# A decoder layer's middle stretch: earlier slab splits, earlier group sums, a two-operation norm, and router work in one block

## The edit

The first half of the output matrix has its four slabs split at the end of the `pg` products and ahead of the first `pa`; two slabs of the second half are split around `pa` 3 and 5, with the rounding (`hi`) in front of the product's own steps and the remainder (`lo`) behind them. The sum over the attention groups starts after the first `pg` product rather than the third. The norm of a tile is two operations for each of its two results, straight from the unnormed row, rather than one shared and two for each. All transposes and logits of the router stand behind the last `wo` product.

```diff
-    between = {2: 0, 3: 1, 5: 2}
+    between = {0: 0, 2: 1, 4: 2}
     for ct in range(KD):
         zs_next(("pg", ct, pgn[ct // 4]))
         if ct in between:
             steps.append(("combine", between[ct]))
+        if ct == KD - 2:
+            split(won[0], 0, 1)
     for t in range(4):
         z(("yattT", t, None))
+    split(won[0], 2, 3)
     for ct in range(KD):
-        if ct < 4:
-            split(won[0], ct)
-        elif ct % 2 == 0:
-            split(won[1], ct // 2 - 2)
+        if ct in (3, 5):
+            steps.append(("hi", 4 * won[1] + ct // 2 - 1))
         z(("pa", ct, pan))
+        if ct in (3, 5):
+            steps.append(("lo", 4 * won[1] + ct // 2 - 1))
     steps.append(("mT", 0))
     split(won[1], 2, 3)
-    after_wo = {4: [("u2T", 0)], 5: [("lg", 0)], 6: [("u2T", 1)], 7: [("lg", 1), ("u2T", 2), ("lg", 2)]}
     for j in range(2 * NT):
         z(("wo", j, won[j % 2]))
-        steps.extend(after_wo.get(j, []))
-    steps.extend([("u2T", 3), ("lg", 3)])
+    for t in range(NT):
+        steps.extend([("u2T", t), ("lg", t)])
...
-            elif kind == "split":
+            elif kind in ("split", "hi"):
                 slab_hi(a)
...
                 if half:
-                    norm_rows(x1[:, t, :])
-                    scale_rows(u2[:, t, :], x1[:, t, :], mods[:, 2, :], mods[:, 1, :]).then_inc(u2_rdy, 1)
+                    row_stats(x1[:, t, :], lrs)
+                    normed(u2[:, t, :], x1[:, t, :], mods[:, 2, :], mods[:, 1, :]).then_inc(u2_rdy, 1)
                     dve.wait_ge(ln_alpha, 2)
-                    scale_rows(x1[:, t, :], x1[:, t, :], ln_g[:, :], ln_b[:, :]).then_inc(x1_rdy, 1)
+                    normed(x1[:, t, :], x1[:, t, :], ln_g[:, :], ln_b[:, :]).then_inc(x1_rdy, 1)
...
-        def norm_rows(v):
-            row_stats(v, lrs)
-            link(dve.tensor_scalar(v, v, bnag[:, 0:1], lrs, ALU.subtract, ALU.mult))
-
-        def scale_rows(o, v, g, b):
-            link(dve.tensor_tensor(o, v, g, ALU.mult))
-            return dve.tensor_tensor(o, o, b, ALU.add)
+        def normed(o, v, g, b):
+
+            link(dve.scalar_tensor_tensor(out=o, in0=v, scalar=bnag[:, 0:1], in1=g, op0=ALU.subtract, op1=ALU.mult))
+            return dve.scalar_tensor_tensor(out=o, in0=o, scalar=lrs, in1=b, op0=ALU.mult, op1=ALU.add)
...
-            elif kind == "split":
+            elif kind in ("split", "lo"):
                 slab_lo(a)
```

## The computation

```python
y_att = dilated_attention(qd, kd, vd, rel_bias)      # three groups, softmax-weighted sum
merged = sigmoid(ga) * (y_gla @ w_proj_gla) + sigmoid(gd) * (y_att @ w_proj_attn)
y = merged @ w_out
x = layer_norm(alpha * x + g1 * y, ln1_g, ln1_b)
u = x * (1.0 + sc2) + sh2
y = hier_moe(u, ...)        # router logits u @ w_rg, u @ w_re, then the experts
x = layer_norm(alpha * x + g2 * y, ln2_g, ln2_b)
```

## Baseline

| what | before |
|---|---|
| median of 3 runs | 1416.69 us (1415.6 to 1417.41) |
| profiled execution | 1417.01 us, span 1415.0 us |
| PE busy | 1316.2 us (93%) |
| DVE busy | 1023.0 us (72%) |
| ACT busy | 692.5 us (49%) |
| chain that ended last | PE 82%, DVE 10%, ACT 3% |

### One profiled run, no edit

How to read it: one execution, slowest core, us unless ns; L and a number is a source line. 1 busy time by engine, 2 the same in 40 slices (tenths; PEclk the granted TensorE clock), 3 DMA queues, 4 the chain that set the end, 5 groups by cost and what they waited for, 6 DMA issues and landing times.

```text
span 1415.0 us, 18135 instructions
## 1 busy us (share of the span) xinstructions
PE 1316.2 (93%) x6322; PEld 1061.0 (75%) x6322; DVE 1023.0 (72%) x1103; ACT 692.5 (49%) x846; POOL 368.1 (26%) x210
## 2 busy tenths in 40 slices
PE   3899899999999999999898899999999999999990
PEld 2577676667898898888677478888888888888870
DVE  6777657743443333436698879999999999999975
ACT  2422344434333433461221267777777777777750
POOL 0100000000000000000001315656666655566532
PEclk8899999999999999999998899999999999999995
DMA  9975311103203223252516589999999999999923
GB/s 349 370 293 202 119 60 60 45 16 119 75 16 111 69 75 119 75 182 89 208 64 237 233 314 367 370 373 370 372 367 365 367 378 374 371 375 366 365 86 121
DMA packets 72866, 314.43 MB, mean 222 GB/s; under 512 B 14898, under 2 KB 15058, under 8 KB 47984
## 3 DMA queue, kind: packets, MB, share of 16 engines
q1 hardware_dynamic: 57488, 283.36, 53.7%
q0 software_dynamic: 14752, 28.29, 6.6%
q10 hardware_dynamic: 576, 2.10, 0.4%
HBM read 313.58 MB, written 28.95 MB: 242 GB/s over the span
## 4 chain that ended last, share of the span: by engine, by line
PE 82%; DVE 10%; ACT 3%; SPq 2%; issue 2%; DMA 2%; DVEq 0%; ACTq 0%; POOLq 0%
PE ps L954 12%; PE ps L956 12%; PE ps L955 12%; PE ps L739 11%; PE ps L741 11%; PE ps L740 11%; PE ps L866 2%; PE ps L944 2%; PE ps L908 1%; DVE d_lo L1254 1%; PE ps L844 1%; PE ps L841 1%; PE ps L971 1%; SPq L485 1%; PE ps L878 1%
## 5 line engine op out<-in xcount | busy, mean ns | idle before, releaser
L1643 DVE TENSOR_TENSOR w_lo<-w_raw,w_hi 128x2048 fp32r<-128x2048 f32 x192 | 433.1, 2285 | 23.4 <-ACT w_hi L1165 23.4
L1165 ACT CAST w_hi<-w_raw 128x2048 fp32r<-128x2048 f32 x192 | 357.8, 1921 | 0.0
L673 POOL DMA_INDIRECT y_d<-yb,ui x32 | 169.6, 5299 | 156.5 <-DVE yb L1651 131.5
L954 PE MATMUL ps<-w_hi,xT_hi 128*128 128x512 f32 x512 | 206.5, 403 | 2.4 <-DVE xT_lo L1656 2.4
L956 PE MATMUL ps<-w_hi,xT_lo 128*128 128x512 f32 x512 | 200.8, 392 | 0.0
L955 PE MATMUL ps<-w_lo,xT_hi 128*128 128x512 f32 x512 | 200.7, 392 | 0.0
L1254 DVE TENSOR_TENSOR d_lo<-d_raw,d_hi 128x1024 fp32r<-128x1024 f32 x96 | 115.1, 1222 | 75.9 <-ACT d_hi L1027 74.9
L739 PE MATMUL ps<-uT_hi,d_hi 128*128 128x512 f32 x384 | 155.2, 404 | 0.0
L741 PE MATMUL ps<-uT_hi,d_lo 128*128 128x512 f32 x384 | 150.8, 393 | 0.0
L740 PE MATMUL ps<-uT_lo,d_hi 128*128 128x512 f32 x384 | 150.6, 392 | 0.0
L954 PEld LDWEIGHTS ps<-w_hi,xT_hi 128*128 128x128 f32 x512 | 97.1, 190 | 21.4 <-DVE xT_lo L1656 2.8
(11 more groups left out here) (314 smaller groups left out, 2197.3 us busy)
## 6 DMA issues: line engine op xcount, KB each, us to landing
w_raw<-in SPq DMA_DIRECT2D x192, 1024.0 KB, 7.3
d_raw<-in SPq DMA_DIRECT2D x96, 512.0 KB, 3.3
ada_buf<-in SPq DMA_DIRECT2D x8, 2048.0 KB, 9.4
ada_w<-in SPq DMA_DIRECT2D x8, 1024.0 KB, 14.0
att_d<-Og POOLq DMA_DIRECT2D x2, 1056.0 KB, 7.7
O<-att_d POOLq DMA_DIRECT2D x2, 1056.0 KB, 8.2
x_in<-in SPq DMA_DIRECT2D x1, 2048.0 KB, 13.7
brep_d<-bvec_d POOLq DMA_DIRECT2D x2, 1024.0 KB, 19.3
```

The costliest lines, as they stand in the source:

```text
L673: pool.indirect_dma_start(y_d, bass.IndirectOffsetOnAxis(ap=idxs[s], axis=0), yb[s][:, :], None, bounds_check=S - 1, oob_is_err=False, com ...
L954: pe.matmul(dst, a_hi[:, k, :], hi[:, w], start=(k == 0), stop=False)
L1165: act.copy(w_hi[n % NHI][:, :], w_raw[j][:, :]).then_inc(w_hi_rdy, 1)
L1643: dve.tensor_tensor(w_lo[j][:, :], w_raw[j][:, :], w_hi[n % NHI][:, :].bitcast(f32), ALU.subtract).then_inc(w_lo_rdy, 1)
```

## Forecast, written ahead of the run

VectorE, behind ScalarE's rounding, was taken as the bound. Output product 6.6 us earlier, norm 3.4 us and a 0.95 us wait saved, some given back by the router: 8.5 to 9 us gained, 1408 us, range 1404 to 1412.5.

## On the chip

Run time went down by 0.58%.

The changed kernel takes 1409.03 us (median of nine, 1404.96 to 1413.18), the kernel before beside it 1417.41 us: a ratio of 0.9942, 95% interval 0.9931 to 0.9953, by that ratio 8.2 us less. The profiled execution took 1408.84 us, its span 1406.8 us.

A forecast was written before the change was run, and what follows sets the result against it.

The forecast's parts named there:

- The projection at TensorE's pace: Attention projection: with slab splits moved, first product about 4 us, then seven of 2.72 us; output product's first evacuation 6.6 us earlier.
- The norm, 3.4 us: Norm of the token tiles: the 0.81 us pass over each tile goes, four times on VectorE's path, 3.4 us.
- The wait of 0.95 us for the last output product goes: End of the output product: VectorE's 0.95 us wait for the last product should disappear.
- The block of four router tiles: Router behind the last output product: four tiles at 3.4 us end at 764 to 765, near 770 with two at half clock.
- The earlier group sums gain nothing: Sums over attention groups, started earlier: they fall under TensorE-bound products and gain nothing.
- The experts' stage shifts as a whole: Experts' stage, after the router: it should move earlier as a whole.
- The forecast's way to a slower kernel: Router block: clock halves, four tiles take 25 us to 776, slabs also wait behind loads; about 1420 us, slower given 0.03.

## Looking back

### Why the prediction was right

The forecast was 8.5 to 9 us less, 1408 us; 8.2 us less and 1409.03 us were measured. The main cause is the one it named: with the slab splits out of the attention projection, the output product starts 6.6 us earlier. With those splits alone moved, the kernel took 1411.91 us (0.9959 of the time before, 0.9943 to 0.9976), 5.8 us of the 8.2. With them put back, and all else changed, it took 1419.0 us (1.0007, 0.9995 to 1.0019): no gain left in the median, though part of that loss is a slower router block in that kernel (21.03 us from last evacuation to logits, against 14.78) and not the splits. The length of the stage is free of that. From the first evacuation of the projection to the first of the output product it is 34.7 us wherever the splits stand inside, and 28.1 to 28.5 us wherever they do not: 6.2 to 6.6 us.

In the two profiled executions the lead grows by 6.55 us in that stage, by 2.40 us from there to the last evacuation of the output product (the norm, and the wait that went), and by 0.37 us from there to the logits. Of the 9.41 us at the logits, 1.2 us are lost behind them.

Step by step:

- **The projection at TensorE's pace, first evacuation of the output product near 715, 6.6 us earlier.** It came at 714.99, 6.64 us earlier, with products 2.72 us apart on average. Before, most steps of VectorE held an evacuation, an addition, the remainder of the merged tile and the remainder of a slab, with a wait of 1.04 us for ScalarE's rounding, 4.3 us in all; the rounding stood behind ScalarE's copy of the merged tile, which waited 2.73 us for VectorE itself. With four slabs moved ahead, and the rounding of two others in front of the step and their remainder behind it, VectorE's eight steps took 2.72 us each on average, TensorE's own pace. The projection's splits were moved together, so the two ways of moving them were not priced apart.
- **The norm, 3.4 us.** Mis-sized: 2.5 us on the way to the last normed tile. The pass of 0.81 us is gone, but each of the four operations left grew from 1.23 to 1.28 us, so a tile takes 11.85 us rather than 12.45: 0.60 us, not 0.85, in three tiles, and 0.73 us in the fourth, where only two of the four count. With the old norm in the changed kernel the time was 1411.65 us, 2.8 us more, on overlapping intervals.
- **The wait of 0.95 us for the last output product goes.** It did; a wait of 0.35 us for the second output product came in its place, because VectorE now arrives before it.
- **The block of four router tiles, logits at 764 to 765 at full clock, near 770 with two tiles at half, 768 taken.** In the profiled execution they were ready at 766.9, with 3.6 us a tile rather than 3.4 and a clock that fell only in the last tile's logits. So the last normed tile, ready at 760.17 (the forecast had 759), waited for TensorE, which began on it at 762.23. The forecast named full clock, two tiles at half and four at half as alternatives for the kernel; the runs point to a block whose length changes from execution to execution. With the splits put back it ran at a granted clock of 0.60, 6.06 us a tile, and last evacuation to logits was 21.03 us against 14.78. That the sum came out within about 1 us is therefore in part luck: the norm was taken too long, the clock was taken to fall earlier than it did here, and the kernel's nine times run from 1404.96 to 1413.18 us, about as wide as the forecast's range.
- **What the block is worth.** Interleaving the router again in the changed kernel gave 1409.36 us, no difference that can be seen; the block alone in the kernel before gave 1419.84 us (1.0004, 0.9986 to 1.0022). It removes a wait of 1 to 2 us and puts a stretch of small matmuls with gaps in its place, whose clock decides whether that was a gain.
- **The earlier group sums gain nothing.** By themselves so: with the sums early and the splits put back, the eight gated products take 38.09 us from first to last evacuation, as before. But they make room: in the changed kernel it is 38.08 us, and with the splits moved and the sums left late it was 38.84, 0.76 us more.
- **The experts' stage shifts as a whole.** Nearly. At the logits the lead was 9.41 us, at the last scatter of expert rows 8.18. Where VectorE reduces the router's counts 0.92 us of it had gone, because the matmuls of constants ahead of the ranks took 7.92 us instead of 6.77, at the fallen clock, and ended last. By the first expert product the lead was back at 9.11. Its first matmuls, 0.43 us apart rather than 0.23 for 4.3 us rather than 2.6, took most of what was lost after that, half of the difference or 0.9 us. The other hundreds of microseconds ran with the same lead.

The forecast's way to a slower kernel, the clock halved behind the last output product for all four tiles, is real: it is what was recorded, from the second tile on, with the splits put back. It took 6.25 us there (21.03 against 14.78), less than the 9 us that the splits and the norm had brought by the last evacuation. A wait for a slab's load was seen once in the changed kernel, 1.76 us on ScalarE at 696.23; it held VectorE up by 0.18 us, which was made good by the end of the projection.

The clock goes with the spread of 8 us in the changed kernel's times. The mean granted clock of each execution is on record: 0.973 in the two fastest of the nine (1404.96 and 1406.04 us), 0.964 in the slowest (1413.18 us). One full-width matmul of constants in each of the block's gaps kept the granted clock of the block at 1.00 and gave 1405.72 us, with all five times within 0.62 us and a mean clock of 0.973 in each. The Trainium skill says on its page "TensorE: Matmul & The Clock Gate" (Part 1, the HAM clock gate) that the array's clock is set by how busy TensorE has been lately. These runs agree: with the gaps filled TensorE was busy for all of 15 us at a clock of 1.00, and where they were left open the clock was 0.60 to 0.65 in three executions and 0.94 in a fourth. But the block is not the whole of it. In the profiled executions it accounts for 0.84 us of the 3.4 us between the two spans, and 1.64 us arise between the first two scatters of expert rows, near the first of which the changed kernel's clock fell to 0.82 and 0.84 in two stretches of 5 us. Kernels without a block spread by 4 to 5 us too (1405.94 to 1410.18 us with the router interleaved again). Only one execution of each kernel was profiled, so where the clock fell in the others is not known.

### What to carry to other kernels

Where two engines hand a tile to and fro inside each step (round, take the remainder, evacuate), count one step against the bottleneck's step; if it is longer, move the part that needs nothing of this step ahead of the loop, under a stretch that the bottleneck fills alone. Here that brought the output product forward by 6.6 us and was worth 5.8 us of the time when made alone, in a gain of 8.2. The operation saved in the norm came next by the length of its stage (1.83 us); the times do not resolve it. Before gathering small TensorE work into a block behind the large products, ask what its gaps do to the granted clock, and look at the spread of the times as well as the median.

### What the runs showed that was not expected

- A block of transposes and 36-column logits, with gaps of 0.73 us, began at full clock (3.6 us a tile) and fell to half (6.06 us a tile) somewhere inside: within the second tile in three profiled executions, within the last in a fourth. In the stretch with a granted clock of 0.60 TensorE was counted as busy for 20.25 of 23 us.
- Adding four matmuls took 3.3 us off the median (1409.03 to 1405.72 us, two comparisons in which the kernel before took 1417.41 and 1417.08). In the traces less than a third of that lies in the block itself; half of it arises between the first two scatters of expert rows.
- The block alone in the kernel before gave times as low as 1410.88 us, 6 us under the kernel before. A full-clock block accounts for about 1414.5: the profiled 1419.99 us less the 5.5 us by which last evacuation to logits exceeds that of the kernel with filled gaps (19.43 against 13.94). The mean granted clock was 0.975 in that execution and 0.967 in the profiled one, so a higher clock elsewhere may hold the rest; no trace shows where.
- An operation on 128x1024 with a scalar per partition and a second tile took 1.28 us, one on two tiles 1.23 us.
